# A decoder step on one core: the sample's input product in the mixer's first tile, merged gate exponentials, and h copies behind the row weights

## The chip, the cores and the metric

The kernel runs on one core of a Trainium2 chip. Its engines work side by side, each with its own instruction stream, and meet through semaphores: PE (TensorE, matrix products and transposes), DVE (VectorE), ACT (ScalarE), POOL (GpSimd, which here issues gathers) and SP (SyncE, which issues plain transfers). The metric is the device time of one execution in microseconds, the median of several.

## The reference

One step of a decoder layer for two groups that share the weights: a prompt of 1024 rows and a sample of 8 rows. Everything is float32.

```python
h = rmsnorm(x, norm_mix)
z = h @ w_in                        # 1024 x 1792: q 512, k 128, v 128, conv a 512, conv gate 512
q, k = rmsnorm per head; glu = a * sigmoid(gate)
mixed = [ window attention(q, k, v) | silu(layernorm(31-tap conv(glu))) ]
x = x + mixed @ w_out
h = rmsnorm(x, norm_ffn)            # experts: 8 heads, 16 choices of 16384 each
s = queries (h @ w_pq) times sub_keys;  eid, top_s = best 16 of 16 x 16 pairs
g = softmax(top_s);  w = g * gelu(u[eid] . h);  x = x + sum over 128 choices of w * v[eid]
x = x + (p @ w_ple) * sigmoid(rmsnorm(x, norm_ple) @ w_gate)
```

The sample does the same with its cached keys, values and convolution state.

## The kernel before

The program has two blocks, `mixer` (to about 553 us) and `experts`. Rows are worked in eight prompt tiles of 128 (`NT`, `P`), and the 8 sample rows (`NB`) form a ninth.

**Mixer.** SP loads x, the small rows, w_in in eight pieces of 128 of its rows, w_out and so on, in the order of its code. PE transposes a tile's normed x (L730), multiplies it with w_in into four banks of PSUM named ZB (`product`, L743: three of 512 columns and one of 256, eight steps of k each), and the first tile does this k by k as w_in lands. A later tile's product is cut up (`project`) and put between the steps of the tile in front. ACT and DVE then make q, k, v and glu of ZB (`evacuate`, `gate_sigmoid`, `qk_sums`); PE turns them and makes scores; DVE does the convolution by products and sums (L634, L635, four pieces of 128 channels). All engines loop over `prompt_tile(t, next_rows, norm_rows)`. Before the change, the sample's x is normed and transposed inside tile 6 and multiplied inside tile 7, as a next tile of 8 rows. PSUM's other half is TB. The weights of the ranking's queries (`wq`) are loaded where w_in was, once the last product is done.

**Experts.** For each tile, 128 choices j: POOL gathers for each row its expert's u and v (1 MB a choice, L1099) into a ring of eight buffers. DVE takes the dot of u and h (L1366); ACT makes the row's weight from it (`row_weight`: Gelu L1155, times gate L1158, and for PE a diagonal matrix L1165); PE adds v with that diagonal (L1565), for four of five choices, and DVE adds the fifth (L1377). A buffer is free, and its next gather issued, when its row has been added. The next tile's ranking (queries, scores, the best pairs, and the gates, which are exponentials normalised per head) is cut into parts of two heads and placed between the rows by tables of j written out by hand (`RANK_AT`, `DELAY`). Each engine's code says at which j it does what, and it does it in that order.

**Last tile.** There is no next tile, and the sample's queries, scores, lists, names and gates stand between the rows. At j = 75 to 82 PE spreads one sample row of h over 128 partitions, through a product with a column of the identity (L1662), into the buffer QB; ACT copies it out (L1260) before PE may overwrite QB. The sample's 8 x 128 rows are then gathered 128 at a time and worked like the others (`SAMPLE_AT`).

Of the kernel before, what the change touches and what calls it, by code (L numbers as in the profile page):

```python
# [6 lines left out]
ALU = mybir.AluOpType  # L7
# [38 lines left out]
SAMPLE_AT = tuple(range(95, 95 + 2 * NB, 2))  # L46
# [22 lines left out]
def part_no(q, p):  # L69
    return p if q == 0 else len(START) + (q - 1) * len(STEADY) + p  # L70

# [84 lines left out]
def hymba_step(nc, x_prompt, x_sample, cache_k, cache_v, state_conv, p_prompt, p_sample, norm_mix, w_in,  # L156
# [4 lines left out]
    with ExitStack() as ctx:  # L161
        def sb(name, shape, dt=F32):
# [19 lines left out]
            small=ahead(16))  # L182
        for name in ("wq_in", "rank_rows_in", "xq_landed", "xq_rms", "hn_ready", "hnT_ready", "hT_copied", "keysT_ready",
                     "keysT_copied", "act_rank_step", "dve_rank_step"):
            ranking[name] = ctx.enter_context(nc.semaphore(name))
# [11 lines left out]
def mixer(nc, ident, eps, norm_cols, arena, x1, x_prompt, x_sample, cache_k, cache_v, state_conv, norm_mix, w_in,  # L197
# [5 lines left out]
    with ExitStack() as ctx:  # L203
# [60 lines left out]
        assert take.at[0] <= AHEAD, take.at[0]  # L264
        products = arena[:, ARENA - P * TAPS:ARENA].rearrange("p (t j) -> p t j", j=TAPS)
# [17 lines left out]
        act_step, dve_step, act_on, dve_on, pool_on = sem("act_step"), sem("dve_step"), sem("act_on"), sem("dve_on"), sem("pool_on")  # L283
        kT_new, bias_out = sem("new_key_copied"), sem("bias_row_stored")
# [15 lines left out]
        def _(sp):  # L300
# [4 lines left out]
            sp.dma_start(x_in, x_prompt[0, 0:P, :]).then_inc(x_landed, 16)  # L305
            sp.dma_start(chan_rows[0:TAPS, :], conv_dw_w).then_inc(rows_in, 16)
# [19 lines left out]
            sp.dma_start(wout_w[:, GROUP:KD, :], w_out[QW:D, :].rearrange("(k p) n -> p k n", p=P)).then_inc(out_w_in, 16)  # L326
            sp.dma_start(x_res, x_prompt[0, 0:P, :]).then_inc(res_landed, 16)
# [21 lines left out]
            sp.wait_ge(xn_ready, NT)  # L349
            sp.dma_start(x_in[0:NB, :], x_sample[:, 0, :]).then_inc(x_landed, 16)  # L350
# [20 lines left out]
            sp.wait_ge(z_ready, NT + 1)  # L371
# [63 lines left out]
        A_FIRST, A_STEPS = 2, 11  # L435

        @block.scalar
        def _(act):
# [5 lines left out]
            def evacuate(t, R):  # L444
                act.wait_ge(z_ready, t + 1)
                nc.scalar.activation(squares[0:R, 0:QW + KW], ZB[0:R, 0:QW + KW], ACT.Square).then_inc(qk_squared, 1)
                if R == NB:
                    act.wait_ge(tail_stored, 48)
                nc.scalar.activation(vwin[0:R, 1, :], ZB[0:R, ZV:ZV + KW], ACT.Copy).then_inc(v_ready, 1)
# [3 lines left out]
            def gate_sigmoid(t, R):  # L453
                nc.scalar.activation(gate[0:R, :], ZB[0:R, ZG:ZG + CONV], ACT.Sigmoid).then_inc(sig_ready, 1)
# [23 lines left out]
            def prompt_tile(t, next_rows, norm_rows):  # L478
                steps = Chain(act, act_step, t * A_STEPS + A_FIRST)
# [5 lines left out]
                if norm_rows:  # L485
                    x_norm(t + 2, norm_rows, steps)
# [13 lines left out]
                assert steps.n == (A_STEPS if norm_rows else A_STEPS - 1), steps.n  # L500
# [3 lines left out]
            x_norm(0, P, steps)  # L504
            act.wait_ge(window_cleared, 3)
# [5 lines left out]
            with act.Fori(0, NT - 2) as t:  # L511
                prompt_tile(t, P, P)
            prompt_tile(NT - 2, P, NB)
# [4 lines left out]
            steps = Chain(act, act_step, t * A_STEPS + A_FIRST - 1)  # L518
# [48 lines left out]
        D_FIRST, D_STEPS = 4 + FIRST_STEPS, 20  # L567
# [3 lines left out]
        def _(dve):  # L571
# [15 lines left out]
            def heads_and_glu(t, R, steps):  # L587
# [8 lines left out]
                TT(q_out, ZB[0:R, 0:QW].rearrange("p (kv i d) -> p kv i d", kv=KV, i=GROUP),  # L596
                   rstd10[0:R, 0:HEADS].rearrange("p (kv i) -> p kv i", kv=KV).unsqueeze(3).to_broadcast([R, KV, GROUP, HD]),
                   ALU.mult)
                steps.link(TT(k_out, ZB[0:R, ZK:ZV].rearrange("p (h d) -> p h d", d=HD),
# [4 lines left out]
                TT(glu[0:R, :], ZB[0:R, ZA:ZA + CONV], gate[0:R, :], ALU.mult).then_inc(glu_ready, 1)  # L604
# [36 lines left out]
            def prompt_tile(t, next_rows, norm_rows, first=False):  # L641
                steps = Chain(dve, dve_step, t * D_STEPS + D_FIRST)
# [10 lines left out]
                x_gain(t + 1, next_rows)  # L653
# [1066 lines left out]
```

## Time and profile before

| | us |
|---|---|
| median of 3 runs | 3258.28 (3258.1 to 3260.47) |
| profiled execution | 3268.31 |
| its span | 3266.6 |
| PE busy in the span | 2643.6 (81%) |
| DVE busy | 2543.8 (78%) |
| ACT busy | 1262.1 (39%) |
| POOL busy | 1002.4 (31%) |

The expert gathers are 1082 of 1140 MB moved. Busy shares are averages over two blocks with different limits, so they are read by stage. A row of windows has, in this order: start and end, length, the busy time (and number of instructions) of PE, PE's weight loads, DVE, ACT and POOL, the clock that PE was granted (1.00 is 2.4 GHz, 0.50 is 1.2 GHz), the busy share of the DMA engines, and GB/s moved. A row of the timeline has start, duration, engine, line, operation, what it writes and reads, and in brackets the idle time in front of it and what ended that. A product of two float32 matrices leaves two rows for each instruction of the program (64 for the 32 products of a tile).

### The profile page before, as it was taken

How to read it: one execution, taken by the hardware profiler on the slowest of the kernel's cores; microseconds unless marked ns; L12 is line 12 of the kernel's file. 1: busy time of each engine (PE TensorE's matmuls, PEld its weight loads, DVE VectorE, ACT ScalarE, POOL GpSimd, SP SyncE). 2: the span in 40 equal slices, each digit the busy share in tenths (PEclk: the TensorE clock that was granted, in tenths of full speed). 3: DMA queues.
4: the chain of work that ended last, by engine and by line, in shares of the span. 5: the costliest groups of instructions: out<-in, count | busy, mean ns of one | idle time of the engine just before them, and what ended most of it. 6: DMA issues, size and time to landing. Idle time of an engine off the chain costs nothing.

```text
span 3266.6 us, 27633 instructions
## 1 busy us (share of the span) xinstructions
PE 2643.6 (81%) x8042; PEld 1294.4 (40%) x8042; DVE 2543.8 (78%) x4886; ACT 1262.1 (39%) x3582; POOL 1002.4 (31%) x1072
## 2 busy tenths in 40 slices
PE   6899898778887878787878887788788877878988
PEld 3555444434433433344334433443344333434422
DVE  4889984898876887688868886888688868886555
ACT  2332333344343434333443444344434443444333
POOL 1000000333333333333333333343333333333232
PEclk8999998899998999989999999999989988998889
DMA  6000004999999999999999999999999999999996
GB/s 208 20 32 26 26 29 150 419 409 420 420 420 420 418 416 415 420 408 416 415 420 412 412 416 419 415 408 419 419 412 416 412 420 414 414 411 416 365 382 259
DMA packets 168790, 1140.53 MB, mean 349 GB/s; under 512 B 21241, under 2 KB 24937, under 8 KB 35521
## 3 DMA queue, kind: packets, MB, share of 16 engines
q0 software_dynamic: 148608, 1082.20, 80.5%
q1 hardware_dynamic: 20040, 56.71, 4.9%
q8 instruction: 57, 0.93, 0.1%
q14 instruction: 85, 0.69, 0.1%
HBM read 1129.65 MB, written 10.69 MB: 349 GB/s over the span
## 4 chain that ended last, share of the span: by engine, by line
DMA 34%; PE 22%; DVE 17%; ACT 6%; issue 4%; POOL 0%; ACTq 0%; DVEq 0%; POOLq 0%
DMA arena<-in_peer_uv_dram,arena 34%; PE VA L1565 16%; DVE arena L1366 7%; DVE XP L1377 2%; DVE arena L1297 2%; PE QB L1598 2%; PE QB L1545 2%; DVE arena L1294 2%; ACT arena L1165 1%; ACT L1155 1%; DVE arena L1301 1%; ACT arena L1158 1%; PE QB L1662 1%; ACT L1144 1%; ACT arena L1155 1%
## 5 line engine op out<-in xcount | busy, mean ns | idle before, releaser
L1565 PE MATMUL VA<-arena 128*128 128x512 f32 x3232 | 1683.7, 661 | 526.7 <-ACT arena L1165 524.9
L1366 DVE CUSTOM_DVE_ANT_0 arena<-arena,HP 128x1024 f32<-128x1024 f32 x1024 | 1232.2, 1218 | 502.6 <-DMA arena<-in_peer_uv_dram,arena 493.5
L1099 POOL DMA_INDIRECT arena<-in_peer_uv_dram,arena x1032 | 981.0, 951 | 1691.9 <-PE VA L1565 931.1
L1565 PEld LDWEIGHTS VA<-arena 128*128 128x128 f32 x3232 | 624.0, 206 | 1426.0 <-ACT arena L1165 798.1
L1155 ACT ACTIVATE arena<-arena 128x1 f32<-128x1 f32 x1024 | 206.3, 201 | 1378.6 <-DVE arena L1366 1364.9
L1165 ACT ACTIVATE arena<-ident,arena 128x128 f32<-128x128 f32 x808 | 324.3, 401 | 76.8 <-ACT arena L1158 2.6
L1158 ACT ACTIVATE arena<-arena 128x1 f32<-128x1 f32 x1024 | 301.5, 294 | 33.3
L1545 PEld LDWEIGHTS QB<-arena 128*128 128x128 f32 x2048 | 254.3, 196 | 63.7 <-issue 63.7
L1377 DVE SCALAR_TENSOR_TENSOR XP<-arena,XP 128x1024 f32<-128x1024 f32 x200 | 256.8, 1284 | 16.7 <-ACT arena L1158 16.7
L1545 PE MATMUL QB<-arena 128*128 128x128 f32 x2048 | 253.6, 279 | 2.6 <-PEq L203 2.6
L743 PE MATMUL ZB<-arena 128*128 128x512 f32 (+3 forms) x576 | 225.2, 547 | 12.3 <-DVE arena L579 12.3
L743 PEld LDWEIGHTS ZB<-arena 128*128 128x128 f32 (+1 forms) x576 | 102.9, 181 | 125.2 <-issue 107.0
L427 POOL COPY arena<-arena 128x1024 f32<-128x1024 f32 x8 | 8.3, 1040 | 445.5 <-DVE arena L652 445.5
L784 PE MATMUL ZB<-arena 128*128 128x512 f32 (+1 forms) x288 | 141.1, 643 | 0.0
L635 DVE TENSOR_REDUCE arena<-arena 128x128 f32<-128x3968 f32 x32 | 137.1, 4286 | 1.1
L1598 PE MATMUL QB<-arena 128*128 128x512 f32 (+1 forms) x288 | 136.5, 603 | 1.3 <-DVE arena L1437 1.3
L634 DVE TENSOR_TENSOR arena<-arena 128x3968 f32<-128x3968 f32 x32 | 137.1, 4286 | 0.3
L1294 DVE MAX8 arena<-arena 128x8 f32<-128x128 f32 (+1 forms) x388 | 118.6, 332 | 14.8 <-ACT arena L1137 7.9
L1297 DVE FIND_INDEX8 arena<-arena 128x8 uint32<-128x128 f32 (+1 forms) x388 | 124.8, 329 | 0.0
L730 PE MATMUL TB<-ident,arena 128*128 128x128 f32 (+5 forms) x270 | 43.9, 310 | 56.6 <-DVE arena L618 24.8
L1366 DVE DVE_READ_ACCUMULATOR2_ANT arena<- 128x1 f32 x1024 | 84.2, 82 | 0.0
L784 PEld LDWEIGHTS ZB<-arena 128*128 128x128 f32 (+1 forms) x288 | 54.6, 197 | 71.4 <-issue 71.3
(213 smaller groups left out, 1611.5 us busy)
## 6 DMA issues: line engine op xcount, KB each, us to landing
arena<-in_peer_uv_dram,arena POOLq DMA_INDIRECT x1032, 13.1
arena<-x SPq DMA_DIRECT2D x17, 512.0 KB, 7.9
arena<-in_x_prompt_dram SPq DMA_DIRECT2D x16, 512.0 KB
arena<-in_peer_wq_dram SPq DMA_DIRECT2D x8, 1024.0 KB, 14.8
arena<-in_w_in_dram SPq DMA_DIRECT2D x8, 896.0 KB, 12.8
x<-arena SPq DMA_DIRECT2D x8, 512.0 KB
arena<-in_w_ple_gate_dram SPq DMA_DIRECT2D x1, 4096.0 KB, 27.3
out_dram<-arena SPq DMA_DIRECT2D x7, 512.0 KB
```

Source lines behind the costliest of these rows:

```text
L743: return nc.tensor.matmul(ZB[0:R, cols], hT[:, k, 0:R], win_w[:, k, cols], start=(k == 0), stop=(k == KD - 1))
L784: last = nc.tensor.matmul(ZB[0:R, (first_bank + c) * BANK:(first_bank + c + 1) * BANK], mixedT[:, k, 0:R], wout_w[:, k, c * BANK:(c + 1) * ...
L1099: nc.gpsimd.indirect_dma_start(rows[slot(turn)], None, peer_uv, bass.IndirectOffsetOnAxis(ap=index, axis=0)).then_inc(landed[slot(turn)], 16)
L1155: steps.link(nc.scalar.activation(dot, dot, ACT.Gelu))
L1158: nc.scalar.activation(dot, dot, ACT.Copy, scale=gates[:, t % 2, k:k + 1]).then_inc(weights_ready, 1)
L1165: nc.scalar.activation(diag[:, n % DIAGS, :], ident[:, :], ACT.Copy, scale=dot).then_inc(diag_ready, 1)
L1297: last = nc.vector.max_index(out_i[:, m, part8], out[:, m, part8], values[:, m, :])
L1366: nc.vector.tensor_tensor_reduce(out=u_row(turn), in0=u_row(turn), in1=HP[:, :], scale=1.0, scalar=0.0, op0=ALU.mult, op1=ALU.add, accum_o ...
L1377: nc.vector.scalar_tensor_tensor(out=xf if k == CHOICES - 1 else XP[:, :], in0=v_row(turn), scalar=weight, in1=XP[:, :], op0=ALU.mult, op1 ...
L1545: last = nc.tensor.matmul(QB[:, at:at + P], wq[k][:, m * P:(m + 1) * P], hT[:, k, :], start=(k == 0), stop=(k == KD - 1))
L1565: last = nc.tensor.matmul(VA[:, c:c + BANK], diag[:, n % DIAGS, :], v_row(turn)[:, c:c + BANK], start=v_turn(k) == 0, stop=v_turn(k) == PE ...
L1598: last = nc.tensor.matmul(QB[0:R, c:c + BANK], x2T[:, k, 0:R], w_gate[:, k, c:c + BANK], start=(k == 0), stop=(k == KD - 1))
```

## The change

It has three parts, and one shift.

1. The sample's x is loaded second, normed and transposed at the start. Its products with banks 0 and 3 of w_in stand beside the first tile's, one pair for each k, in TB; banks 1 and 2 follow behind the transposes of tile 1, in ZB. ACT copies the results to memory (`zs_qkv`, `zs_ag`), and the sample's steps after tile 7 read them there. In tiles 6 and 7 the sample's norm, transposes and product are gone.
2. In the ranking of tiles 1 to 7 the exponentials and the normalising of parts 0, 1 and 2 are done once, at part 2's place, 96 wide rather than 32.
3. In the last tile ACT's copies of h stand behind the row weight at j = 77 to 84, rather than in front of it at j = 76 to 83. PE's spreads keep their places. The sample's other steps there move one j later, and in every tile a few steps (gate sigmoid, norm, the sum of the finish) do too.

```diff
-SAMPLE_AT = tuple(range(95, 95 + 2 * NB, 2))
+SAMPLE_AT = tuple(range(96, 96 + 2 * NB, 2))
+def gate_heads(q, p):
+    if q == 0:
+        return slice(START[p][0], START[p][0] + START[p][1]), 1
+    return {2: (slice(0, 6), 3), 3: (slice(6, 8), 1)}.get(p, (None, 0))
...
             sp.dma_start(x_in, x_prompt[0, 0:P, :]).then_inc(x_landed, 16)
+            sp.dma_start(x_res[0:NB, :], x_sample[:, 0, :]).then_inc(xs_landed, 16)
...
+            sp.wait_ge(xsT_ready, 1)
             sp.dma_start(x_res, x_prompt[0, 0:P, :]).then_inc(res_landed, 16)
...
-            sp.wait_ge(z_ready, NT + 1)
+            sp.wait_ge(z_ready, NT)
             for k in range(KD - 1):
                 sp.dma_start(wq_main[:, k, :], peer_wq[k * P:(k + 1) * P, :]).then_inc(wq_in, 16)
...
+            def sample_z_first():
+                act.wait_ge(zs_ready, 1)
+                nc.scalar.activation(zs_qkv[:, 0:BANK], TB[0:NB, 0:BANK], ACT.Copy)
+                nc.scalar.activation(zs_ag[:, 3 * BANK - ZA:], TB[0:NB, BANK:BANK + DIN - 3 * BANK], ACT.Copy).then_inc(zs_taken, 1)
...
             gate_sigmoid(0, P)
+            sample_z_first()
             heads_copy(0)
...
-            prompt_tile(NT - 2, P, NB)
+            prompt_tile(NT - 2, P, -1)
             prompt_tile(NT - 1, NB, 0)
...
             x_transposes(0, P)
+            pe.wait_ge(xs_ready, 1)
+            for k in range(KD):
+                last = transpose(TB[:, 3 * BANK + k * NB:3 * BANK + (k + 1) * NB], x_res[0:NB, k * P:(k + 1) * P], NB)
+            last.then_inc(xsT_ready, 1)
             pe.wait_ge(hT_ready, 1)
+            pe.wait_ge(hTs_ready, 1)
             for k in range(KD):
                 pe.wait_ge(win_in[k], 16)
                 for c in range(4):
                     last = product(P, c, k)
-            last.then_inc(z_ready, 1)
+                if k == KD - 1:
+                    last.then_inc(z_ready, 1)
+                sample_product(TB, 0, k)
+                last = sample_product(TB[:, BANK:2 * BANK], 3, k)
+            last.then_inc(zs_ready, 1)
+            pe.wait_ge(zs_taken, 1)
             heads_and_glu(0, P)
             scores(0)
             x_transposes(1, P, beside=0)
+            pe.wait_ge(glu_ready, 1)
+            for c in (1, 2):
+                for k in range(KD):
+                    last = sample_product(ZB[:, (c + 1) * BANK:(c + 2) * BANK], c, k)
+            last.then_inc(zs_ready, 1)
             prompt_tile(0, P, P, first=True)
...
             def exponentials(q, p):
-                head, heads = parts_of(q)[p]
-                part = slice(head * TOPK, (head + heads) * TOPK)
+                heads, parts = gate_heads(q, p)
+                if not parts:
+                    return
+                part = slice(heads.start * TOPK, heads.stop * TOPK)
...
-                        if 76 <= j < 76 + NB:
-                            act.wait_ge(h_spread, j - 75)
-                            nc.scalar.activation(h_bc[:, j - 76, :], QB[:, :], ACT.Copy).then_inc(hbc_ready, 1)
...
                     if j:
                         row_weight(t, j - 1)
+                    if t == LAST and 77 <= j < 77 + NB:
+                        act.wait_ge(h_spread, j - 76)
+                        nc.scalar.activation(h_bc[:, j - 77, :], QB[:, :], ACT.Copy).then_inc(hbc_ready, 1)
```

What moves is best seen in the order of an engine's instructions. In the changed kernel the helpers have other line numbers: transposes are L777 (before L730), products L790 (before L743), the sample's products L794, a row weight L1229, L1232, L1239 (before L1155, L1158, L1165), the gates' exponential L1218 (before L1144), the copy of h L1344 (before L1260).

PE at the mixer's start, before: the transposes of tile 0, and the products of its first k and the start of the second.

```order
L730 MATMUL ZB<-ident,arena 128x128 [waits xn_ready,const_cols_made]
L730 MATMUL ZB<-ident,arena 128x128 x7
L743 MATMUL ZB<-arena 128x512 [waits w_in_in0,hT_ready]
L743 MATMUL ZB<-arena 128x512 x2
L743 MATMUL ZB<-arena 128x256
L743 MATMUL ZB<-arena 128x512 [waits w_in_in1]
```

The same place now.

```order
L777 MATMUL ZB<-ident,arena 128x128 [waits xn_ready,const_cols_made]
L777 MATMUL ZB<-ident,arena 128x128 x7
L777 MATMUL TB<-ident,arena 128x8 [waits sample_xn_ready]
L777 MATMUL TB<-ident,arena 128x8 x7
L790 MATMUL ZB<-arena 128x512 [waits w_in_in0,sample_hT_ready,hT_ready]
L790 MATMUL ZB<-arena 128x512 x2
L790 MATMUL ZB<-arena 128x256
L794 MATMUL TB<-arena 8x512
L794 MATMUL TB<-arena 8x256
L790 MATMUL ZB<-arena 128x512 [waits w_in_in1]
```

Eight transposes and a second wait stand in front of the first product, and two products of the sample behind every k.

ACT in the last tile, before, from row weight 74 on; row 75 is added by DVE and so has no diagonal, and `sample_h_spread` is raised by PE's spread.

```order
L1155 ACTIVATE arena<-arena 128x1 [waits dots_ready]
L1158 ACTIVATE arena<-arena 128x1 [waits b_act_step]
L1165 ACTIVATE arena<-ident,arena 128x128 [waits weights_ready,v_rows_used_pe]
L1260 ACTIVATE arena<-QB 128x1024 [waits sample_h_spread]
L1155 ACTIVATE arena<-arena 128x1 [waits dots_ready]
L1158 ACTIVATE arena<-arena 128x1 [waits b_act_step]
L1260 ACTIVATE arena<-QB 128x1024 [waits sample_h_spread]
```

The same place now, from row weight 75 on.

```order
L1229 ACTIVATE arena<-arena 128x1 [waits dots_ready]
L1232 ACTIVATE arena<-arena 128x1 [waits b_act_step]
L1229 ACTIVATE arena<-arena 128x1 [waits dots_ready]
L1232 ACTIVATE arena<-arena 128x1 [waits b_act_step]
L1239 ACTIVATE arena<-ident,arena 128x128 [waits weights_ready,v_rows_used_pe]
L1344 ACTIVATE arena<-QB 128x1024 [waits sample_h_spread]
L1229 ACTIVATE arena<-arena 128x1 [waits dots_ready]
```

The first copy of h stood in front of row weight 75 and stands behind row weight 76 now.

ACT at a gate exponential of a steady tile, before and now.

```order
L1144 ACT_TABLE_LOAD
L1144 ACTIVATE arena<-arena 128x32 [waits gate_shifted]
L1155 ACT_TABLE_LOAD
L1155 ACTIVATE arena<-arena 128x1 [waits dots_ready]
L1158 ACTIVATE arena<-arena 128x1 [waits b_act_step]
```

```order
L1218 ACT_TABLE_LOAD [waits gate_shifted]
L1218 ACTIVATE arena<-arena 128x96
L1229 ACT_TABLE_LOAD
L1229 ACTIVATE arena<-arena 128x1 [waits dots_ready]
L1232 ACTIVATE arena<-arena 128x1 [waits b_act_step]
```

The shape is the same, 96 columns wide, and it stands there twice a tile rather than four times; here the wait for DVE has moved in front of the table load.

## Rows read from the trace of the kernel before

**Rows 1.** The page's part 4, the chain that ended last, by engine.

```profile
DMA 34%; PE 22%; DVE 17%; ACT 6%; issue 4%; POOL 0%; ACTq 0%; DVEq 0%; POOLq 0%
```

**Rows 2.** Windows: six steady expert tiles, then the last tile.

```profile
948.60:2920.20 1971.60, 1556.04 (x4504) 743.03 (x4504) 1568.75 (x3386) 803.37 (x2373) 728.89 (x769) 0.92 1.01 415
2920.20:3248.80 328.60, 287.79 (x779) 124.14 (x780) 198.26 (x321) 129.94 (x379) 109.61 (x114) 0.89 0.93 377
```

**Rows 3.** Windows in the last tile: ahead of the spreads, and in them.

```profile
3040.00:3070.00 30.00, 27.36 (x113) 15.27 (x112) 19.05 (x36) 9.97 (x36) 12.39 (x14) 1.00 1.02 421
3076.00:3097.00 21.00, 20.64 (x23) 6.90 (x24) 13.10 (x32) 9.42 (x19) 2.81 (x3) 0.50 0.79 294
```

**Rows 4.** Timeline of PE at the mixer's start: start, us, work, idle before.

```profile
17.14 26.00 PE L743 MATMUL ZB<-arena 128*128 128x512 f32 x64 [1.32 <-DVE arena L579]
...
47.38 0.93 PE L730 MATMUL TB<-ident,arena 128*128 128x128 f32 x5 [4.25 <-DVE arena L602]
...
67.69 15.99 PE L743 MATMUL ZB<-arena 128*128 128x512 f32 x32 [10.98 <-DVE arena L579]
```

**Rows 5.** Windows of the mixer: the first product, a part of it, tile 7.

```profile
17.00:43.00 26.00, 25.86 (x64) 12.73 (x64) 0.08 (x1) 0.00 (x0) 0.00 (x0) 1.00 0.94 248
22.00:24.00 2.00, 2.00 (x6) 0.87 (x5) 0.00 (x0) 0.00 (x0) 0.00 (x0) 1.00 0.42 157
470.00:482.00 12.00, 12.00 (x29) 2.52 (x28) 11.86 (x6) 0.76 (x3) 0.00 (x0) 1.00 0.27 91
```

**Rows 6.** Timeline of PE in a later tile and in tiles 6 and 7.

```profile
354.38 13.90 PE L743 MATMUL ZB<-arena 128*128 128x512 f32 x32
...
462.03 0.67 PE L730 MATMUL ZB<-ident,arena 8*128 8x8 f32 x8
...
469.69 13.90 PE L743 MATMUL ZB<-arena 128*8 128x512 f32 x32
...
495.64 3.62 PE L743 MATMUL ZB<-arena 128*8 128x256 f32 x16
```

**Rows 7.** Timeline of ACT: tile 0's sigmoid.

```profile
46.53 0.60 ACT L454 ACTIVATE arena<-ZB 128x512 f32<-128x512 f32 x1
```

**Rows 8.** Timeline of DVE: tile 0, tile 7, and a dot of the last tile.

```profile
100.05 0.82 DVE L584 TENSOR_REDUCE arena<-arena 128x10 f32<-128x640 f32 x1 [3.08 <-ACT arena L446]
...
469.79 1.22 DVE L628 TENSOR_TENSOR arena<-ZB,arena 128x1024 f32<-128x1024 f32 x1 [4.19 <-PE ZB L784]
...
3072.67 1.22 DVE L1366 CUSTOM_DVE_ANT_0 arena<-arena,HP 128x1024 f32<-128x1024 f32 x1 [1.26 <-DMA arena<-in_peer_uv_dram,arena]
```

**Rows 9.** Timeline of ACT at a steady tile's second exponential.

```profile
2121.83 1.28 ACT L1144 ACT_TABLE_LOAD   x1
2123.12 0.23 ACT L1144 ACTIVATE arena<-arena 128x32 f32<-128x32 f32 x1
```

**Rows 10.** Groups by line, ACT: busy, mean ns, idle before and its end.

```profile
L1155 ACT ACTIVATE arena<-arena 128x1 f32<-128x1 f32 x1024 | 206.3, 201 | 1378.6 <-DVE arena L1366 1364.9
...
L1144 ACT ACT_TABLE_LOAD x32 | 41.1, 1283 | 0.6
```

**Rows 11.** The window behind that exponential.

```profile
2122.40:2126.40 4.00, 2.11 (x6) 0.80 (x5) 3.86 (x9) 3.71 (x9) 3.15 (x3) 1.00 0.96 352
```

**Rows 12.** Timeline of PE in the last tile: three of the eight spreads.

```profile
3073.27 1.98 PE L1662 MATMUL QB<-arena,ident 8*128 8x512 f32 x4
3076.36 3.78 PE L1662 MATMUL QB<-arena,ident 8*128 8x512 f32 x4 [1.11 <-ACT arena L1260]
...
3098.62 2.33 PE L1662 MATMUL QB<-arena,ident 8*128 8x512 f32 x4
```

**Rows 13.** Timeline of ACT there: copy 0, and row weight 76.

```profile
3071.46 1.03 ACT L1260 ACTIVATE arena<-QB 128x1024 f32<-128x1024 f32 x1 [0.92 <-PE QB L1662]
...
3076.20 0.19 ACT L1155 ACTIVATE arena<-arena 128x1 f32<-128x1 f32 x1
...
3076.82 0.40 ACT L1165 ACTIVATE arena<-ident,arena 128x128 f32<-128x128 f32 x1
```

More of the change, by code:

```diff
@@ L264, in mixer @@
         assert take.at[0] <= AHEAD, take.at[0]
+        spare = ranking["spare"]
+        zs_qkv = spare[0:NB, 0:ZA]
+        zs_ag = ranking["hT"].rearrange("p a b -> p (a b)")[0:NB, :]
+        hTs = spare[:, ZA:ZA + KD * NB].rearrange("p (k t) -> p k t", t=NB)
+        ssq_s, rms_s, rstd_s = (small[0:NB, i:i + 1] for i in range(10, 13))
         products = arena[:, ARENA - P * TAPS:ARENA].rearrange("p (t j) -> p t j", j=TAPS)
@@ L453, in gate_sigmoid @@
             def gate_sigmoid(t, R):
-                nc.scalar.activation(gate[0:R, :], ZB[0:R, ZG:ZG + CONV], ACT.Sigmoid).then_inc(sig_ready, 1)
+                nc.scalar.activation(gate[0:R, :], zs_ag[:, CONV:2 * CONV] if R == NB else ZB[0:R, ZG:ZG + CONV], ACT.Sigmoid).then_inc(sig_ready, 1)
             def conv_rms(t, R):
@@ L499, in prompt_tile @@
                     heads_copy(t + 1)
-                assert steps.n == (A_STEPS if norm_rows else A_STEPS - 1), steps.n
+                assert steps.n == (A_STEPS if norm_rows > 0 else A_STEPS - 1), steps.n
             steps = Chain(act, act_step)
@@ L504, in _ @@
             x_norm(0, P, steps)
+            act.wait_ge(xs_landed, 16)
+            steps.link(nc.scalar.activation(squares[0:NB, :], x_res[0:NB, :], ACT.Square, accum_out=ssq_s))
+            nc.scalar.activation(rms_s, ssq_s, ACT.Sqrt, bias=eps[0:NB, :], scale=1.0 / D).then_inc(xs_squared, 1)
             act.wait_ge(window_cleared, 3)
@@ L510, in _ @@
             assert steps.n == A_FIRST, steps.n
-            with act.Fori(0, NT - 2) as t:
+            prompt_tile(0, P, P, first=True)
+            with act.Fori(1, NT - 2) as t:
                 prompt_tile(t, P, P)
-            prompt_tile(NT - 2, P, NB)
+            prompt_tile(NT - 2, P, -1)
             prompt_tile(NT - 1, NB, 0)
             t, R, rows = NT, NB, HEADS * NB
-            steps = Chain(act, act_step, t * A_STEPS + A_FIRST - 1)
+            steps = Chain(act, act_step, t * A_STEPS + A_FIRST - 2)
             act.wait_ge(gluT_ready, t + 1)
@@ L641, in prompt_tile @@
             def prompt_tile(t, next_rows, norm_rows, first=False):
-                steps = Chain(dve, dve_step, t * D_STEPS + D_FIRST)
+                steps = Chain(dve, dve_step, t * D_STEPS + D_FIRST - (1 if next_rows == NB else 0))
                 dve.wait_ge(s_ready, t + 1)
@@ L805, in prompt_tile @@
                 last.then_inc(pT_ready, 1)
-                if not first:
+                if first:
+                    pe.wait_ge(zs_taken, 2)
+                else:
                     pe.wait_ge(x1_ready, t)
-                project(next_rows, (2,))
+                if next_rows == P:
+                    project(P, (2,))
                 pe.wait_ge(pT_copied, t + 1)
@@ L845, in _ @@
                 prompt_tile(t, P, P)
-            prompt_tile(NT - 2, P, NB)
+            prompt_tile(NT - 2, P, -1)
             prompt_tile(NT - 1, NB, 0)
@@ L1140, in exponentials @@
             def exponentials(q, p):
-                head, heads = parts_of(q)[p]
-                part = slice(head * TOPK, (head + heads) * TOPK)
+                heads, parts = gate_heads(q, p)
+                if not parts:
+                    return
+                part = slice(heads.start * TOPK, heads.stop * TOPK)
                 act.wait_ge(gate_shifted, part_no(q, p) + 1)
-                nc.scalar.activation(gates[:, q % 2, part], gates[:, q % 2, part], ACT.Exp).then_inc(gexp_ready, 1)
+                nc.scalar.activation(gates[:, q % 2, part], gates[:, q % 2, part], ACT.Exp).then_inc(gexp_ready, parts)
             def place_h(t):
@@ L1351, in normalise_gates @@
             def normalise_gates(q, p):
-                head, heads = parts_of(q)[p]
-                these = slice(head, head + heads)
+                these, parts = gate_heads(q, p)
+                if not parts:
+                    return
+                n = these.stop - these.start
                 per_head = gates[:, q % 2, :].rearrange("p (h k) -> p h k", k=TOPK)[:, these, :]
```

128 lines of the change are left out of this document (78 added, 50 removed).

## Prediction

> **What bounds the kernel now.** I read the page's chain of waits first. The gather of the expert rows holds 34% of it, PE 22%, DVE 17% and ACT 6% [rows 1]: no single engine sets the end. So I read the windows by stage. Over six steady expert tiles the DMA engines are busy throughout and move 415 GB/s [rows 2]; the best 30 us of the last tile reach 421 GB/s [rows 3]. The expert tiles are a stream of gathered rows at about its limit, and an engine matters there only where it holds a buffer of the ring back. The last tile is weaker, at 377 GB/s [rows 2]; part of its loss lies from 3076 to 3097 us, at 294 GB/s, where the h rows are spread [rows 3]. The mixer (the first 553 us) is another machine: few transfers, a long first product on PE, then a DVE bound by its convolution. I therefore price each part in its own stage: the sample's product in the mixer, the exponentials in the steady tiles, the copies in the last tile.
>
> **Part A: the sample's product in the first tile.** What it adds first. Before, the 32 products of tile 0 with w_in stand as 64 rows of 26.00 us on PE, from 17.14 to 43.14 us, with no wait inside [rows 4]. They could hide the sample's products only if they waited for w_in. They don't: PE is busy 25.86 of 26 us, and after 22 us the queues fall to 157 GB/s, so the burst with w_in (7.3 MB) is over when PE is a fifth through [rows 5]. Now each k also has two products for the sample, one of 512 columns and one of 256. On PE eight rows cost what 128 rows cost: 32 rows of 512 columns take 13.90 us in tile 7 (8 rows) and 13.90 in a tile of 128 [rows 6]. Each product is two rows of the trace, so one of 512 columns takes 13.90 / 16 = 0.87 us, and one of 256 takes 3.62 / 8 = 0.45 [rows 6]. A pair is 1.32 us. The semaphore for tile 0 is raised before the last pair, so 7 pairs lie in front: 7 x 1.32 = 9.3 us. The eight small transposes and the multiplication by the gains stand before the first product: 0.67 us for eight on PE in tile 6 [rows 6], partly beside the first tile's own; I take 0.3. PE's next work now also waits until ACT has taken two banks, behind the sigmoid, which ends 0.25 us before that work starts [rows 4, 7]: a copy of 512 columns like the sigmoid's 0.60 [rows 7] and one of 256 at about 0.35 (estimate, half the columns) give 0.6 + 0.35 - 0.25 = 0.7 us. First half: 0.3 + 9.3 + 0.7 = 10.3 us. SP also waits for the transposes before it loads the residual, with w_q's last piece and the norm rows queued behind; it already waits until about 14 us there for the next x, whose rows tile 0 must have normalised, and none of these is used before 60 us, so I count nothing.
>
> The second half, 16 products of 512 columns (13.90 us), goes behind tile 1's transposes, where PE idles 10.98 us [rows 4]. It overshoots by 13.90 - 10.98 = 2.9 us. The product behind that gap takes 15.99 us where a later tile's takes 13.90 [rows 4, 6]; with PE at work in front I expect 2.1 of that back: +0.8, with the late start of ACT's and DVE's answers +1.2 (0.8 to 2.5). None of it is absorbed: DVE itself waits 3.08 us for this stretch's result at 100 us [rows 8], and DVE is the bound from there on.
>
> What it removes: in tile 7 the sample's 64 rows, 13.90, half of that again for the third bank, and 3.62 = 24.5 us on PE [rows 6]. But DVE is the bound there: from 470 to 482 us it is busy 11.86 of 12 us [rows 5]. PE's product lay beside that work, so its removal is worth nothing. In tile 6 the eight transposes (0.67 us) stand before the output product that releases DVE, which waited 4.19 us for it [rows 6, 8]: -0.6. Against it stands that PE idles more at the end and may work slower behind that, as the 15.99 us behind an idle time show [rows 4]: +0.3. The weights of the ranking may load some 8 us sooner, for which nobody waits.
> A = 10.3 + 1.2 - 0.6 + 0.3 = 11.2, say +11 us (9.5 to 13.5).
>
> **Part B: three parts' exponentials at once.** Four exponentials per steady tile become two: 14 fewer over seven tiles, each with two table loads of 1.283 us and 0.23 us of its own [rows 9, 10]: 14 x 2.80 = 39 us of ACT; and 42 short DVE operations of some 0.18 us. ACT, however, idles 1378.6 us before its weights, waiting for DVE's dots [rows 10], so only stalls of the gather pay. In the 4 us behind one such exponential the stream falls to 352 GB/s [rows 11]: 4 x (1 - 352 / 420) = 0.65 us. If both that go cost this much in every tile, 14 x 0.65 = 9 us; but DVE, too, is busy 3.86 of those 4 us with ranking that remains. The other end is a merged exponential that makes the gates late: +1 us. I take -3, a third of the larger. Of the table load, the Trainium skill ("ScalarE: Activation LUTs", "What ACT_TABLE_LOAD costs") states that a drain comes on top, some 2.7 us for a switch. The trace disagrees: the exponential starts 0.01 us behind a load of 1.28 [rows 9]; by the page the saving on ACT would be 28 x 2.7 = 76 us (estimate), still under its idle time.
>
> **Part C: the copies behind the weights.** Spread 1 on PE started at 3073.27, since copy 0 stood in front of row weight 75 (3071.46 to 3072.49) [rows 12, 13]. Now copy 0 stands behind row weight 76. Its dot starts at 3072.67 and takes 1.22, a weight takes about 1.04 with its diagonal (3076.20 to 3077.22), a copy 1.03 [rows 8, 13]: 3073.9 + 1.04 + 1.03 = 3076.0. Spread 1 starts 2.8 us later, and PE has nothing else before it, since row 75 is added by DVE. Then spread and addition alternate as before. The clock decides the rest: in 3076 to 3097 PE was busy 20.64 of 21 us at a granted 0.50, and a spread took 3.78 us in place of 1.98; from 3098.62 on the clock came back [rows 3, 12]. With the same stretch, only moved, C is +2.8, about +3. With half clock through all eight: the step of 2.33 us and the two or so behind it, at 1.98, become 3.78 (5 us more): +8. With full clock throughout, six steps lose 1.8 us each and the one of 2.33 another 0.35; with 1.6 for a step at the end (taken as half done at the low clock), 2.8 - 12.7 = -10. I take +3, since nothing in the change alters what PE does in the stretch.
>
> **Part D.** All sample steps of the last tile stand one row later, likewise four small steps of every tile: a row is about 2.5 us, but the last sample addition is long done before the tile's end. 0 (-0.5 to +0.5).
>
> **Sum.** 11 - 3 + 3 + 0 = +11 us. The profiled execution took 3268.31 us, 1.7 over its span, and is 0.3% above the median of 3258.28; the sum is taken from its stages, so it goes 3268.3 to 3279.3, and the median from 3258.3 to 3269.
>
> **Rivals.**
> 1. *The first products are hidden.* If w_in arrives late in the changed kernel (the sample's rows are loaded in front of it), the pairs fill PE's waits, and A is about +1: 3258 to 3260. For it: the DMA engines count as 94% busy in that window; against: no wait in PE's row, and the drop to 157 GB/s at 22 us [rows 4, 5]. 5%.
> 2. *The clock holds during the copies.* By working back to back PE keeps its clock: C is -10 and the sum 11 - 3 - 10 = -2: 3256. For it: full clock before 3076 and from 3098.62 on with the same mix [rows 3, 12]. Against: 20.64 busy of 21 us at 0.50. The Trainium skill ("TensorE: Matmul & The Clock Gate", "Part 1: The HAM clock gate") says that activity releases the throttle; by that rule this stretch would be at 2.4 GHz, and the trace disagrees, at 1.2. 14%.
> 3. *Faster: merged exponentials free the ring.* If ACT's table switches are what keeps the steady stream at 415 rather than 420 GB/s, the gain is up to 328.6 x (1 - 415 / 420) = 3.9 us a tile, over seven tiles 27 us: 3258 + 11 + 3 - 27 = 3245. It turns the sign from some 14 us, half of that bound. For it: the dip behind the exponential [rows 11], and ACT on the chain with 6% [rows 1]. Against: much of the dip stands where DVE ranks. 10%.
> 4. *Half clock through all copies*: +5 more, 3274. 5%.
>
> **How the numbers follow.** The forecast has 66%, with a range of its own of 3263 to 3280. A measurement here can't tell less than about 0.2% (6.5 us) from no change: 3251.8 to 3264.8. Faster is rival 3: 0.10. Same is rivals 1 and 2 and the low end of the forecast: 0.05 + 0.14 + 0.06 = 0.25. Slower is the rest of the forecast and rival 4: 0.60 + 0.05 = 0.65. The range 3256 to 3281 leaves out rival 3 and some 8% at its ends: A's bounds, B's -9 to +1 and C's -10 to +8 seldom fall on one side together.
>
> **What the next profile shows.** A: on PE one unbroken stretch from 17 to about 54 us in place of 43; DVE's reduction of 100.05 at about 111; the mixer's end some 11 us later. Wrong if tile 0's transposes still start near 47 us. B: 18 exponential table loads in place of 32 [rows 10], and the steady window's GB/s hardly above 415; wrong if it reaches 419. C: spread 1 at 2.8 us after the end of the addition before it, a half-clock stretch of some 22 us; wrong if the clock is full. In all wrong if the expert tiles, counted from their first row, get shorter by more than 10 us.

## The result, and the profile after

The changed kernel is slower. In the first comparison it took 3281.92 us (3274.56 to 3285.45, 5 runs) against 3260.47 for the kernel before: ratio 1.0055, 95% interval 1.0033 to 1.0077. In a second comparison it took 3285.68 us, ratio 1.0075 (1.0060 to 1.0091). The forecast was +11 us, 1.0033, with a range whose upper end, 3281 on 3258.28, is 1.0070; the second comparison passes it. So the direction was right and the size too small: 1.0033 is the lower end of the first interval and lies below the second. The profiled execution of after took 3285.45 us, its span 3283.7, 17.1 over that of before.

Where the 17.1 us lie is read from one mark in each tile, ACT's copy of the tile's h into HP (L1150 before, L1224 after; not the copies of part C). The first mark, shown here before and after, ends the mixer and the first ranking; the last one begins the last tile.

```profile
563.62 1.02 ACT L1150 ACTIVATE HP<-arena 128x1024 f32<-128x1024 f32 x1
578.86 1.02 ACT L1224 ACTIVATE HP<-arena 128x1024 f32<-128x1024 f32 x1
```

| us | before | after | difference |
|---|---|---|---|
| mixer and first ranking, to the first mark | 563.62 | 578.86 | +15.2 |
| first tile, mark to mark | 345.2 | 346.4 | +1.2 |
| six steady tiles | 1968.5 | 1966.7 | -1.8 |
| from the last mark to the end | 389.3 | 391.7 | +2.4 |

The page's chain that ended last, by engine (part 4; compare [rows 1]):

```profile
DMA 36%; PE 19%; DVE 17%; ACT 5%; issue 5%; POOL 1%; ACTq 0%; DVEq 0%; POOLq 0%
```

It has the same owners as before. Chains of two runs differ by some per cent in these shares, so they say little on 17 us of 3284; the windows say more. Six steady tiles, the last tile, and 21 us of the spreads (columns as in [rows 2, 3]):

```profile
965.05:2934.85 1969.80, 1547.70 (x4504) 736.12 (x4504) 1564.67 (x3350) 769.28 (x2333) 728.25 (x769) 0.93 1.01 416
2934.85:3263.45 328.60, 285.65 (x775) 120.90 (x776) 197.00 (x319) 127.36 (x378) 110.69 (x115) 0.90 0.92 376
3090.00:3111.00 21.00, 17.99 (x20) 5.62 (x20) 16.45 (x39) 10.54 (x21) 2.24 (x3) 0.55 0.68 257
```

In the steady tiles ACT is 34 us less busy (769 in place of 803) and the stream hardly faster, 416 in place of 415 GB/s: ACT's work was not in its way. The last row shows the last tile's share of the cost, which is small: PE at a granted 0.55 and 257 GB/s moved, where before had 0.50 and 294 [rows 3].

PE at the mixer's start, after (answers [rows 4]):

```profile
16.11 1.02 PE L777 MATMUL TB<-ident,arena 8*128 8x8 f32 x8
17.68 6.21 PE L790 MATMUL ZB<-arena 128*128 128x512 f32 x8 [0.55 <-DVE arena L617]
23.81 1.46 PE L794 MATMUL TB<-arena 128*8 128x512 f32 x4
25.20 3.27 PE L790 MATMUL ZB<-arena 128*128 128x512 f32 x8
28.41 1.46 PE L794 MATMUL TB<-arena 128*8 128x512 f32 x4
...
52.75 3.27 PE L790 MATMUL ZB<-arena 128*128 128x512 f32 x8
55.95 1.46 PE L794 MATMUL TB<-arena 128*8 128x512 f32 x4
60.81 1.02 PE L777 MATMUL TB<-ident,arena 128*128 128x128 f32 x5 [3.40 <-ACT arena L502]
...
70.16 14.52 PE L794 MATMUL ZB<-arena 128*8 128x512 f32 x32
84.60 14.00 PE L790 MATMUL ZB<-arena 128*128 128x512 f32 x32
98.44 1.91 PE L777 MATMUL TB<-ident,arena 128*128 128x128 f32 x16
```

No idle time stands between products and pairs, so nothing hides the pairs. Tile 0's transposes begin at 60.81 in place of 47.38, and DVE's reduction of [rows 8] at 115.03 in place of 100.05:

```profile
115.03 0.82 DVE L622 TENSOR_REDUCE arena<-arena 128x10 f32<-128x640 f32 x1 [4.53 <-ACT arena L467]
```

DVE waits 4.53 us for it in place of 3.08. From here to the end of the mixer the delay stays between 13.6 and 16.8 us, as DVE's waits differ from tile to tile.

ACT, by line: 18 table loads for the gates' exponentials in place of the 32 of [rows 10], and more idle time rather than less before the weights.

```profile
L1229 ACT ACTIVATE arena<-arena 128x1 f32<-128x1 f32 x1024 | 206.4, 202 | 1420.9 <-DVE arena L1442 1408.0
...
L1218 ACT ACT_TABLE_LOAD x18 | 23.1, 1283 | 0.3
```

PE in the last tile, after (answers [rows 12]), and the first copy on ACT ([rows 13]):

```profile
3085.27 1.98 PE L1738 MATMUL QB<-arena,ident 8*128 8x512 f32 x4
3087.18 1.98 PE L1641 MATMUL VA<-arena 128*128 128x512 f32 x4
3091.90 3.48 PE L1738 MATMUL QB<-arena,ident 8*128 8x512 f32 x4 [2.73 <-ACT arena L1344]
3096.49 3.77 PE L1738 MATMUL QB<-arena,ident 8*128 8x512 f32 x4 [1.11 <-ACT arena L1344]
...
3118.75 2.35 PE L1738 MATMUL QB<-arena,ident 8*128 8x512 f32 x4
```

```profile
3090.84 1.00 ACT L1344 ACTIVATE arena<-QB 128x1024 f32<-128x1024 f32 x1
```

Spread 1 waits 2.73 us for a copy that stands behind row weight 76. It is then already slow: 3.48 us, where before it still took 1.98 [rows 12].

### The profile page after: what moved, and what is told of

The parts are those of the page before. It is cut to its first block, busy times and chain, and to the rows that moved or that the text cites. A ratio compares the mean times of both kernels' runs of the same rounds, so it can differ in the third digit from the quotient of the medians.

```text
span 3283.7 us, 27552 instructions
## 1 busy us (share of the span) xinstructions
PE 2643.4 (80%) x8042; PEld 1288.9 (39%) x8042; DVE 2539.6 (77%) x4844; ACT 1224.7 (37%) x3544; POOL 1001.5 (30%) x1072
## 4 chain that ended last, share of the span: by engine, by line
DMA 36%; PE 19%; DVE 17%; ACT 5%; issue 5%; POOL 1%; ACTq 0%; DVEq 0%; POOLq 0%
DMA arena<-in_peer_uv_dram,arena 36%; PE VA L1641 14%; DVE arena L1442 7%; DVE XP L1453 2%; PE QB L1674 2%; DVE arena L1371 2%; DVE arena L1368 2%; PE QB L1621 1%; ACT arena L1239 1%; DVE arena L1375 1%; ACT arena L1232 1%; ACT L1229 1%; PE QB L1738 1%; POOL arena L1171 1%; ACT arena L1229 1%
## 5 line engine op out<-in xcount | busy, mean ns | idle before, releaser
L1229 ACT ACTIVATE arena<-arena 128x1 f32<-128x1 f32 x1024 | 206.4, 202 | 1420.9 <-DVE arena L1442 1408.0
L1239 ACT ACTIVATE arena<-ident,arena 128x128 f32<-128x128 f32 x808 | 324.3, 401 | 77.7 <-ACT arena L1232 2.2
L1232 ACT ACTIVATE arena<-arena 128x1 f32<-128x1 f32 x1024 | 301.5, 294 | 33.4
L790 PE MATMUL ZB<-arena 128*128 128x512 f32 (+1 forms) x512 | 201.8, 548 | 0.5 <-DVE arena L617 0.5
L835 PE MATMUL ZB<-arena 128*128 128x512 f32 (+1 forms) x288 | 140.1, 640 | 0.0
L790 PEld LDWEIGHTS ZB<-arena 128*128 128x128 f32 x512 | 96.5, 192 | 97.9 <-issue 94.3
L777 PE MATMUL TB<-ident,arena 128*128 128x128 f32 (+4 forms) x278 | 47.9, 322 | 72.7 <-DVE arena L657 24.7
L835 PEld LDWEIGHTS ZB<-arena 128*128 128x128 f32 (+1 forms) x288 | 54.3, 196 | 71.3 <-issue 71.3
```

The costliest lines, as they stand in the source:

```text
L790: return nc.tensor.matmul(ZB[0:R, cols], hT[:, k, 0:R], win_w[:, k, cols], start=(k == 0), stop=(k == KD - 1))
L835: last = nc.tensor.matmul(ZB[0:R, (first_bank + c) * BANK:(first_bank + c + 1) * BANK], mixedT[:, k, 0:R], wout_w[:, k, c * BANK:(c + 1) * ...
L1229: steps.link(nc.scalar.activation(dot, dot, ACT.Gelu))
L1232: nc.scalar.activation(dot, dot, ACT.Copy, scale=gates[:, t % 2, k:k + 1]).then_inc(weights_ready, 1)
L1239: nc.scalar.activation(diag[:, n % DIAGS, :], ident[:, :], ACT.Copy, scale=dot).then_inc(diag_ready, 1)
```

## The experiments

All are compared with the kernel before on the same chip, 5 to 12 runs of each and 23 to 34 of before (in the first comparison 5 of each). There were three such sets beside the first comparison, with medians of before of 3263.33, 3260.63 and 3262.10 us, so sums and differences of ratios below carry the noise of several intervals. Each row gives the marks of its one profile. The last column is PE's mean granted clock in the 50 us from its first spread.

| kernel | ratio (95%) | first mark | six tiles | last mark to end | clock |
|---|---|---|---|---|---|
| before (first profile) | 1 | 563.6 | 1968.5 | 389.3 | 0.69 |
| product alone | 1.0032 (1.0020 to 1.0045) | 577.3 | 1968.7 | 388.8 | 0.73 |
| exponentials alone | 0.9987 (0.9976 to 0.9999) | 565.4 | 1966.2 | 384.5 | 0.80 |
| copies alone | 1.0007 (0.9997 to 1.0018) | 564.9 | 1969.1 | 383.9 | 0.86 |
| product, more of it | 1.0062 (1.0046 to 1.0078) | 583.9 | 1968.0 | 378.4 | 0.90 |
| product and copies | 1.0056 (1.0038 to 1.0074) | 578.7 | 1966.5 | 387.7 | 0.83 |
| exponentials and copies | 1.0016 (1.0002 to 1.0029) | 564.4 | 1967.8 | 388.8 | 0.76 |
| product and exponentials | 1.0034 (1.0022 to 1.0045) | 578.8 | 1967.4 | 377.1 | 0.90 |
| after (first profile) | 1.0055 (1.0033 to 1.0077) | 578.9 | 1966.7 | 391.7 | 0.66 |
| after, again | 1.0075 (1.0060 to 1.0091) | 578.0 | 1966.7 | 397.2 | 0.61 |
| full spreads | 0.9996 (0.9986 to 1.0007) | 564.3 | 1968.6 | 384.5 | 1.00 |
| full spreads, gates sooner | 0.9983 (0.9975 to 0.9992) | 566.3 | 1969.0 | 375.1 | 1.00 |
| the same and exponentials | 0.9980 (0.9971 to 0.9989) | 565.4 | 1966.5 | 376.0 | 1.00 |
| after, full spreads, gates sooner | 1.0034 (1.0023 to 1.0046) | 578.8 | 1966.3 | 377.8 | 0.93 |

### Each part alone

The kernel before with one part of the change, its lines as the diff shows them.

**The product alone.** 

> The kernel before with the first part alone (the sample's product in tile 0). Theory: this part carries nearly the whole loss, +15 us: on PE the first half stands 13 us later by tile 0's transposes (7 pairs of 1.33 us in front of its semaphore, some 3 us more at the low clock at the start, 0.55 for ACT's copies), the second half adds 1.5, and ranking's first copy of h at 578.9 us stands +15 against 563.6. Ratio 1.0046. Rival: the delay of the mixer is partly made up in the expert tiles or is the other parts' (the profiled runs of the two kernels differ by 17 us, with runs of one kernel apart by up to 11): then +5 or less, ratio under 1.0015.

Measured: 1.0032. The first mark stands at 577.3. Over the six profiles with the product as changed it is 578.4 in the mean, over the seven without it 564.9: 13.5 us. It carries most of the loss, though not all: by the timing 0.32% is 10.4 us, between theory and rival.

**The exponentials alone.** 

> The kernel before with the second part alone (three parts' exponentials and normalising at once). Theory: the steady tiles are bound by the gather, so 39 us less work on ACT give 0 to -3 us: six tiles take 1967 us from copy of h to copy of h in place of 1968.5, ratio 0.999 to 1.000. Rival: the table loads hold the ring back, up to 3.9 us in each of seven tiles: -10 to -27 us, ratio 0.992 to 0.997, and the steady window above 417 GB/s.

Measured: 0.9987, that is some 4 us with an interval of 0.3 to 8. Between theory and rival in the timing; the profiles decide it. The six tiles take 1966.8 us in the mean of seven profiles with merged exponentials and 1968.3 in the seven others without them: 1.5 us, not 10 to 27. The two sets touch (product and copies, without merging, has 1966.5), and the first tile takes 0.6 us more with merging (346.3 against 345.7), so over all seven tiles it is 0.9 us.

**The copies alone.** 

> The kernel before with the third part alone (copies of h behind the row weights, the sample's steps one row later). Theory: spread 1 waits 2.7 us for its copy, and the half clock then covers one spread more: the last spread stands 5 us later within its tile, the end 2 to 3 us later; ratio 1.0008, hardly to be told from none. Rival: the stretch of eight copies costs nothing, since ACT's copies no longer hold a weight back: -2 to 0, ratio under 1.0000.

Measured: 1.0007, not to be told from none, as the theory had it. In this profile spread 1 waited 1.72 us, forecast 2.7.

### The price of what stands in front

```diff
                 sample_product(TB, 0, k)
                 last = sample_product(TB[:, BANK:2 * BANK], 3, k)
+                last = sample_product(TB[:, 2 * BANK:3 * BANK], 0, k)
```

> The kernel with the first part alone, and in tile 0 the sample's product of 512 columns done twice for each k (the second into an unused bank): eight more products of 0.87 us. Theory (what stands before tile 0's semaphore is paid in full, since DVE waits for it and the mixer is a chain from there): seven of them lie in front, and the eighth before ACT's copies, so the mixer's end moves by 6 to 7 us more than with the part alone, and the ratio to before goes from 1.0032 to about 1.0052. Rival (the delay is partly taken up later in the mixer): under 3 us more.

Measured: 1.0062, and the first mark at 583.9: 5.5 us over the mean of the six profiles with the product once, forecast 6 to 7. One k now takes 5.45 us from start to start, 0.86 more than the 4.59 of the changed kernel:

```profile
26.25 3.27 PE L783 MATMUL ZB<-arena 128*128 128x512 f32 x8
29.45 2.31 PE L787 MATMUL TB<-arena 128*8 128x512 f32 x6
31.70 0.70 PE L783 MATMUL ZB<-arena 128*128 128x512 f32 x1
```

What stands before tile 0's semaphore is paid nearly in full.

### The surplus: is it in the sum of the parts?

**The changed kernel again.** 

> The changed kernel once more, against the same runs of before as the others. Theory (the parts add up): +0.32% for the product, -0.13% for the exponentials, +0.07% for the copies, together +0.26%, 1.0026, or 1.002 to 1.004. Rival (the parts work on each other, by some 8 us more than their sum): 1.005 or more, as in the first comparison.

Measured: 1.0075. The parts do not add: the sum of the three alone is 1.0026. So pairs of parts were run, each as the diff has them.

> The first and the third part without the merged exponentials. If the surplus comes of these two together (the later mixer, and copies behind the weights): 1.006 or more. If the parts add: 1.0039. If the surplus needs the exponentials too: 1.0039 as well, and the next two tell.

> The second and the third part without the product. If the parts add: 0.9994. If the surplus comes of these two: 1.003 or more, and the last tile takes over 390 us.

> The first and the second part, the copies left in front of the weights. If the parts add: 1.0019. If the surplus comes of these two: 1.005 or more. If it needs the copies behind the weights: 1.0019 or less, and the last tile takes 384 to 389 us.

Measured: 1.0056, 1.0016 and 1.0034, each between what was expected if the parts add (1.0039, 0.9994, 1.0019) and what was expected if the surplus came of that pair. All three pairs stand 0.15 to 0.22% above their sums, with the copies moved or not, and the intervals of a pair and its two parts together are as wide as that. So the pairs single out no part: the surplus of the three together (0.49% in the second comparison, 0.29% in the first) is clear only there, and what it comes of has to be shown in another way. The last tile is where the changed kernel's profiles differ from those of the pairs (391.7 and 397.2 us in place of 377.1 to 388.8). In the profile of product and copies spread 1 did not wait at all (the spreads began 199 us behind the last mark, elsewhere 192 to 194), so there the last tile's 387.7 us do not come of that wait.

### Is it the clock in the spreads?

The table's last two columns go together, if not strictly: among the ten profiles with spreads of 8 rows, 0.90 goes with 377 to 378 us from the last mark to the end, 0.80 to 0.86 with 384 to 388, 0.76 with 389, 0.61 with 397. The next two experiments take this on by giving the spread all 128 rows of h (those past the eighth are zero) in place of eight. The second also moves a store.

```diff
-ident[0:NB, n:n + 1].to_broadcast([NB, P]), hq[0:NB, c:c + BANK],
+ident[:, n:n + 1].to_broadcast([P, P]), hq[:, c:c + BANK],
```

> The kernel before, in which the eight spreads of h contract over all 128 rows of h (those past the eighth are zero, and so is their column of the identity) in place of 8 rows; same number of instructions and columns. Theory: PE's clock falls to half in the spreads because products over 8 of 128 rows count as little work; with 128 rows the granted clock stays at 1.00 from 3070 to 3110 us, a spread takes 1.98 us in place of 3.78, and the last tile gets shorter by 8 to 12 us; ratio 0.997. Rival: the clock falls because PE idles 1.1 to 2.7 us for a copy between two spreads; then the half-clock stretch is there as before, and the time is the same (ratio 0.9995 to 1.0005).

Measured: 0.9996. The theory holds for the clock and fails for the time. PE, with the same idle time of 1.11 us between two spreads as in [rows 12]:

```profile
3072.87 1.88 PE L1662 MATMUL QB<-arena,ident 128*128 128x512 f32 x4
3074.59 1.88 PE L1565 MATMUL VA<-arena 128*128 128x512 f32 x4
3076.30 1.88 PE L1662 MATMUL QB<-arena,ident 128*128 128x512 f32 x4
3079.30 1.98 PE L1662 MATMUL QB<-arena,ident 128*128 128x512 f32 x4 [1.11 <-ACT arena L1260]
3081.12 1.88 PE L1565 MATMUL VA<-arena 128*128 128x512 f32 x4
```

All eight take 1.88 to 1.98 us, at a granted clock of 1.00, that is 2.4 GHz, from 3069 to 3112 us, where the kernel before had 0.50 for 21 us [rows 3]:

```profile
3069.00:3112.00 43.00, 40.11 (x93) 15.60 (x91) 31.79 (x68) 22.59 (x57) 15.81 (x17) 1.00 0.98 381
```

The gain went into another wait, which stands in no other of the fourteen profiles. The sample's first row comes before its gates, on ACT and then on PE:

```profile
3142.46 0.30 ACT L1172 ACTIVATE arena<-arena 128x1 f32<-128x1 f32 x1 [16.18 <-DMA arena<-sample_gates]
```

```profile
3143.14 2.73 PE L1689 MATMUL QB<-arena 128*8 128x512 f32 x3 [17.87 <-ACT arena L1173]
```

The transfers show why (part 6's form, the last number is us to landing). In the kernel before they were short:

```profile
arena<-sample_choices SPq DMA_DIRECT2D x1, 4.0 KB, 2.2
sample_gates<-arena SPq DMA_DIRECT2D x1, 4.0 KB, 5.1
arena<-sample_gates SPq DMA_DIRECT2D x1, 4.0 KB, 2.2
```

Here they are not: the store of the gates was issued behind the load of the choices, took 21.4 us there, and the gates' load waits for it.

```profile
sample_choices<-arena SPq DMA_DIRECT2D x1, 4.0 KB, 5.7
arena<-sample_choices SPq DMA_DIRECT2D x1, 4.0 KB, 20.3
sample_gates<-arena SPq DMA_DIRECT2D x1, 4.0 KB, 21.4
arena<-sample_gates SPq DMA_DIRECT2D x1, 4.0 KB, 24.6
```

From 3069 to 3112 us this kernel moved 381 GB/s and the kernel before 287; that the fuller gather makes these transfers long was not tried apart. The store was moved in front of that load.

```diff
+            sp.wait_ge(s_gates_ready, 1)
+            sp.dma_start(gates_dram..., s_gates[0:SLISTS, :]).then_inc(s_stored, 16)
-            sp.wait_ge(s_stored, 16)
+            sp.wait_ge(s_stored, 2 * 16)
             sp.dma_start(idxT, choice_dram..., ...).then_inc(idxT_landed, 16)
-            sp.wait_ge(s_gates_ready, 1)
-            sp.dma_start(gates_dram..., s_gates[0:SLISTS, :]).then_inc(s_stored, 16)
-            sp.wait_ge(s_stored, 2 * 16)
```

> The kernel before with spreads over 128 rows, and SP stores the sample's gates right behind its choices, ahead of the load of the choices, rather than behind it. With the full clock alone ACT waited 16.2 us for the gates' load at the first sample row, and PE 17.9. Theory: that wait took what the clock had given; the store now takes some 5 us in place of 21, the gates land 20 us sooner, the wait goes, and the last tile gets 5 to 10 us shorter: 0.997 to 0.9985. Rival: the tile is bound by its gathers and the steps behind them, whatever the spreads do: 0.9995 to 1.0005.

Measured: 0.9983 (0.9975 to 0.9992), some 5.5 us faster than before. The store takes 6.4 us, the loads still over 20, the wait for the gates is gone, and the last tile takes 375.1:

```profile
sample_gates<-arena SPq DMA_DIRECT2D x1, 4.0 KB, 6.4
arena<-sample_choices SPq DMA_DIRECT2D x1, 4.0 KB, 23.4
arena<-sample_gates SPq DMA_DIRECT2D x1, 4.0 KB, 26.4
```

Its eleven runs lie within 3.6 us (3254.33 to 3257.89), those of before within 15.7 and those of the full spreads alone within 12.2 (3254.66 to 3266.82). So it took both edits to bring the runs together; the earlier store without full spreads was not run.

> The same with the merged exponentials as well. Theory: the two gains lie in different tiles and add: 4 us more, 0.996 to 0.9975, faster than both kernels. Rival: the exponentials' 0.13% was chance; then as without them.

Measured: 0.9980 (0.9971 to 0.9989). It beats both kernels, but is not told apart from the one without merged exponentials: the 4 us more that were expected did not come. In its profile the six tiles take 2.5 us less, the first tile 1.6 more, the last 0.9 more.

**The changed kernel with both edits.** 

> The changed kernel with spreads over all 128 rows of h, and the gates stored sooner. The changed kernel was 0.55 to 0.75% slower, its three parts alone add to 0.26%. Theory: what is over the sum is the half clock in the spreads, which covers more of them there (the last tile took 391.7 and 397.2 us in two profiles, 384 to 389 in those of the parts); with the clock kept up, the last tile takes 375 to 379 us as in the other two kernels with full spreads, and only the product's price is left: 0.998 + 0.0041 = 1.002 (1.001 to 1.003). Rival: the parts work on each other elsewhere (the mixer, the steady tiles): 1.004 or more.

Measured: 1.0034 (1.0023 to 1.0046), between the two: above the theory's range, and below 1.0075. The last tile takes 377.8 us in place of 391.7 and 397.2, as the theory had it. But the same two edits also gained 0.17% on the kernel before. They take 0.41% off the changed kernel by the second comparison and 0.21% by the first, so 0.24% or 0.04% of the surplus goes with the spreads and the gates. That this is about half of the surplus is shown by the second comparison alone, and hardly clear of its interval. What is left over 0.9980 is 0.54%, some 17 us by the timing; its profile has 13.4 of these at the first mark and 1.8 in the last tile. There the clock still falls, behind the wait for the moved copy:

```profile
3091.30 3.00 PE L1737 MATMUL QB<-arena,ident 128*128 128x512 f32 x4 [3.13 <-ACT arena L1343]
3095.41 3.72 PE L1737 MATMUL QB<-arena,ident 128*128 128x512 f32 x4 [1.11 <-ACT arena L1343]
...
3100.69 1.88 PE L1737 MATMUL QB<-arena,ident 128*128 128x512 f32 x4
```

Both answers given above on the clock (too few rows; idle time between the spreads) have their share. With 128 rows none of the 24 spreads of three profiles was slow, though 1.1 us of idling stands there too; behind 3.1 us two were, and the third was fast again. With 8 rows the clock fell behind 1.1 us in six of the ten profiles, behind 1.7 to 3.6 us in the other four, and in all 39 of 80 spreads took over 2 us, one to seven in a profile. The other 41 took 1.98, so 8 rows alone do not bring it down.

## Why the prediction was right, and where its sizes were off

**Part A, the pairs: mechanism right, 13.5 us in place of 11.** Nothing hid them, rival 1 fell. (13.5 is the mean over profiles; in the two profiles compared here it is 15.2.) The mis-sized step is "A pair is 1.32 us". From the start of one pair to the next product it is 25.20 - 23.81 = 1.39 in after's rows, and a whole k takes 4.59 us (29.79 - 25.20 by the next starts) where before it took 3.01, so a pair adds 1.58. The 0.26 over the rows of [rows 6] appears where the two groups alternate; a third product inside the group cost its 0.86 and no more, so the changes between the groups are the likely place, though nothing took them apart. 7 x 1.58 = 11.1 in place of 9.3. The start came 0.54 late in place of 0.3: 0.36 of it because the small rows of the norm now land behind the sample's (9.18 in place of 8.82 us), a delay that the forecast had not counted, and 0.18 for the sample's own norm. ACT's copies cost 0.55, forecast 0.7. In this profile the first k was also slower, 6.13 us to the next group in place of 4.78, with products at 0.86 us for longer (the granted clock of these rows is 1.00, so the low clock that an expectation above names is not in the profile). Over the seven profiles that have the pairs this stretch takes 4.68 to 6.13 us, and in the seven without them the whole first product takes 26.00 (before) to 27.16: the pair of profiles compared here stands at both extremes, so a good part of these 1.35 us is chance.

**The second half: right.** Forecast +1.2; the transposes behind it start 98.44 - 83.52 = 14.92 late, 1.5 over the first half's 13.43. The product behind it took 14.00 us, no longer 15.99, as foreseen. In the tiles behind that the delay drifts up to 17.0 ahead of tile 6's wait, which the forecast did not have.

**The end of the mixer: the two terms were too small and in the wrong proportion.**

```profile
483.94 1.23 DVE L667 TENSOR_TENSOR arena<-ZB,arena 128x1024 f32<-128x1024 f32 x1 [2.21 <-PE ZB L835]
554.73 3.81 PE L1545 MATMUL QB<-arena 128*128 128x128 f32 x32 [2.64 <-PEq L203]
568.35 5.44 PE L1621 MATMUL QB<-arena 128*128 128x128 f32 x32 [2.63 <-PEq L211]
```

The first and the last row are after, the middle one before. In tile 6 DVE's wait of 4.19 us [rows 8] became 2.21, and some 0.7 us of the sample's norm on DVE are gone, which the forecast had not counted: the delay falls there from 17.0 to 14.15, -2.8 (forecast -0.6). At the first ranking PE's 32 products took 5.44 us at a granted clock of 0.69, before 3.81 at 1.00: +1.6 (forecast +0.3). Together -1.2, forecast -0.3.

**Part B: right in kind.** -1.5 us in six tiles and -0.9 over the seven that the forecast of -3 was for; rival 3, the ring freed by the exponentials, fell with 416 GB/s. What ACT no longer works (34 us in the six tiles, forecast 39 in seven) became idle time before the weights.

**Part C: the wait right, the condition wrong.** 2.73 us for spread 1 was forecast as 2.8. But "with the same stretch, only moved" took the half clock of one profile as a property of the kernel. The profile of before was itself at the slow end: 0.69 of the clock, 389 us of last tile, while the four other profiles with the same last tile had 377 to 389. That the two profiles' last tiles differ by 2.4 us, so near the forecast +3, is therefore luck. In after the stretch began a spread sooner, since the longer wait stood in front of it, and lasted longer: 0.66 and 0.61. In the two comparisons the changed kernel stands 0.2 and 0.4% above product and exponentials without the moved copies. That is the direction of rival 4. Rival 2 named the right cause of a gain and the wrong way to it: PE kept its clock with 128 rows in the product, not by working on; and of the 10 us it put on this, 5.5 came by the timing (14 between the two profiles), and only once the gates' transfer was out of the way.

What stays open: why the clock stays down longer when product and exponentials are there beside the moved copies, and whether that is the whole surplus. Nothing in the rows ties the two; the moment at which the stretch begins differs among these kernels, and I could not set it apart from the rest. Open, too, is why the small transfers became long with the full spreads.

## What to carry to other kernels

Work that is put beside a load must be shown to have waiting time there: one unbroken row of PE means that each instruction in front of the semaphore is paid, with the small cost of changing between the groups on top. Before a profile's stretch is used as a price, ask whether it is a mode of that one execution: the runs of before spread from 3255 to 3273 us here, and the last tile of five profiles with the same code for it from 377 to 389, with the profile that was priced at the end of them. And when a bottleneck goes and the time stays, look for the wait that took its place; here it was a 4 KB store queued behind a 4 KB load, both short until the spreads were fast.

## What the runs showed of the hardware

Spreads over 8 rows of the contraction, alternating with additions over 128, ran at a granted clock of 0.50, that is 1.2 GHz, though PE was busy 20.64 of 21 us [rows 3]; the same number of instructions and columns over 128 rows ran at 1.00, 2.4 GHz, behind the same idle time of 1.11 us. The Trainium skill ("TensorE: Matmul & The Clock Gate", "Part 1: The HAM clock gate") speaks of activity that releases the throttle; the trace agrees where the products are full, but in the spreads over 8 rows being busy was not enough. The small transfers between the sample's lists and memory, 4 KB each, landed after 2 to 12 us in eleven profiles; in the three with fast spreads throughout, the loads took 20 to 26 us, and a store 21.4 behind such a load, 6.4 and 7.1 in front of it.
